# A hand-placed buffer arena that begins at a multiple of 512 bytes instead of 32 bytes below it

### What does this kernel compute?

```python
for i in range(DEPTH):                       # 2
    h = rms_norm(x, norm_mix[i])
    mix = gla_mixer(h, ...) if i % 2 == 0 else fox_mixer(h, ...)
    x = x + mix
    h = rms_norm(x, norm_ffn[i])
    x = x + (jax.nn.silu(h @ w_gate[i]) * (h @ w_up[i])) @ w_down[i]
```

### What does the change do?

`base`, the start of the arena, is rounded up to the next multiple of 512 bytes. It moves by 32 bytes, and with it every buffer placed by `at`. The allocations ahead of it (`xres`, `xt`, `raw`, `w_hi`, `w_lo`, `stage`, ...) stay where they are; no instruction, shape or wait changes.

```diff
-        base = nc.sbuf_base
+        ALIGN = 512
+        base = -(-nc.sbuf_base // ALIGN) * ALIGN
         room = [0]
 
         def at(name, shape, offset, dt=F32):
```

### Where does the old version spend its time?

How to read it: one execution, slowest core, us unless ns; L and a number is a source line. 1 busy time by engine, 2 the same in 40 slices (tenths; PEclk the granted TensorE clock), 3 DMA queues, 4 the chain that set the end, 5 groups by cost and what they waited for, 6 DMA issues and landing times.

```text
span 2408.9 us, 30464 instructions
## 1 busy us (share of the span) xinstructions
PE 2385.8 (99%) x10882; PEld 1966.1 (82%) x10882; DVE 1255.9 (52%) x1210; ACT 1070.5 (44%) x1242; POOL 157.0 (7%) x188
## 2 busy tenths in 40 slices
PE   8999999999999999999999999999999999999999
PEld 6788878888888888888888888888888888888887
DVE  4668555555454544444466565555454455444443
ACT  5544454444444444444444455444444444443332
POOL 2224110000000000000011110000000000000000
PEclk9999999999999999999999999999999999999999
DMA  6454545666666666565778777656666666656664
GB/s 205 132 180 145 158 155 175 193 190 185 192 184 195 187 188 187 186 185 184 186 167 183 173 211 168 155 175 185 190 191 187 189 191 183 193 181 197 196 193 130
DMA packets 228184, 435.39 MB, mean 181 GB/s; under 512 B 17444, under 2 KB 17544, under 8 KB 227992
## 3 DMA queue, kind: packets, MB, share of 16 engines
q1 hardware_dynamic: 223040, 429.97, 62.5%
q0 software_dynamic: 752, 4.21, 0.5%
q10 hardware_dynamic: 4328, 0.37, 0.1%
HBM read 432.38 MB, written 2.11 MB: 180 GB/s over the span
## 4 chain that ended last, share of the span: by engine, by line
PE 98%; DVE 1%; ACT 0%; DMA 0%; issue 0%; POOL 0%; DVEq 0%; ACTq 0%
PE acc L333 31%; PE acc L335 31%; PE acc L334 31%; PE tp L303 2%; PE wk L433 1%; DVE w_lo L888 1%; PE wk L485 0%; PE tp L495 0%; DMA xres<-in_x_dram 0%; PE wk L407 0%; PE wk L345 0%; PE wk L346 0%; PE wk L347 0%; PE wk L513 0%; PE wk L512 0%; PE wk L511 0%
## 5 line engine op out<-in xcount | busy, mean ns | idle before, releaser
L888 DVE TENSOR_TENSOR w_lo<-raw,w_hi 128x1024 fp32r<-128x1024 f32 x816 | 1029.7, 1272 | 903.4 <-ACT w_hi L549 903.3
L549 ACT ACTIVATE w_hi<-raw 128x1024 fp32r<-128x1024 f32 x816 | 861.3, 1060 | 1039.3 <-PE acc L335 974.8
L333 PE MATMUL acc<-w_hi,xt_hi 128*128 128x512 f32 x2304 | 906.5, 393 | 5.6 <-DVE w_lo L888 4.0
L335 PE MATMUL acc<-w_hi,xt_lo 128*128 128x512 f32 x2304 | 898.2, 390 | 0.0
L334 PE MATMUL acc<-w_lo,xt_hi 128*128 128x512 f32 x2304 | 897.7, 390 | 0.0
L333 PEld LDWEIGHTS acc<-w_hi,xt_hi 128*128 128x128 f32 x2304 | 433.2, 188 | 97.4 <-DVE w_lo L888 5.4
L335 PEld LDWEIGHTS acc<-w_hi,xt_lo 128*128 128x128 f32 x2304 | 433.1, 188 | 91.3
L334 PEld LDWEIGHTS acc<-w_lo,xt_hi 128*128 128x128 f32 x2304 | 433.5, 188 | 89.2 <-issue 1.0
L333 PE MATMUL acc<-w_hi,ht_hi 128*128 128x512 f32 x704 | 279.5, 397 | 0.0
L335 PE MATMUL acc<-w_hi,ht_lo 128*128 128x512 f32 x704 | 279.1, 396 | 0.0
L334 PE MATMUL acc<-w_lo,ht_hi 128*128 128x512 f32 x704 | 279.0, 396 | 0.0
(11 more groups left out here) (173 smaller groups left out, 888.9 us busy)
## 6 DMA issues: line engine op xcount, KB each, us to landing
raw<-in_ffn_w_gate_dram SPq DMA_DIRECT2D x176, 512.0 KB, 4.3
raw<-in_ffn_w_up_dram SPq DMA_DIRECT2D x176, 512.0 KB, 4.1
raw<-in_ffn_w_down_dram SPq DMA_DIRECT2D x176, 512.0 KB, 4.5
raw<-in_fox_w_in_dram SPq DMA_DIRECT2D x128, 512.0 KB, 5.6
raw<-in_gla_w_in_dram SPq DMA_DIRECT2D x96, 512.0 KB, 4.1
raw<-in_gla_w_o_dram SPq DMA_DIRECT2D x32, 512.0 KB, 4.3
raw<-in_fox_w_o_dram SPq DMA_DIRECT2D x32, 512.0 KB, 4.3
xres<-in_x_dram SPq DMA_DIRECT2D x4, 512.0 KB, 7.8
```

The costliest lines, as they stand in the source:

```text
L333: pe.matmul(o, xh, wh, start=(k == 0), stop=False)
L335: last = pe.matmul(o, xl, wh, start=False, stop=(k == chunks * KC_CHUNK - 1))
L549: nc.scalar.activation(w_hi[:, slot, :], raw[:, slot, :], ACT.Copy).then_inc(hi_done, 1)
L888: nc.vector.tensor_tensor(w_lo[:, slot, :], raw[:, slot, :], w_hi[:, slot, :].bitcast(F32), ALU.subtract).then_inc(lo_done, 1)
```

### What were the times without the change?

| what | value |
|---|---|
| time, median of 3 runs | 2411.53 us (2409.95 to 2412.83) |
| the profiled execution's span | 2408.9 us |
| TensorE matmul busy (union) | 2385.8 us, 99% |
| VectorE / ScalarE busy | 1255.9 us (52%) / 1070.5 us (44%) |
| chain that ended last | TensorE 98%, VectorE 1% |
| granted TensorE clock, seven stretches of the projections | 1.00 in each |
| matmuls with the stationary operand in xt / ht / yt | 6912 / 2112 / 768 |

### What was expected?

The prediction took TensorE to bound the kernel; removing the straddle from 2880 matmuls at 7.4 ns each saves 21.3 us, with nothing added, from 2411.5 us to 2390.0 us, range 2386.0 to 2397.0.

### Did it help?

About level: a run takes 0.22% less time than it did.

The changed kernel takes 2405.42 us (median of 12 runs, 2404.27 to 2406.43) against 2410.0 us for the kernel before, measured beside it (12 runs, 2409.82 to 2413.07). The ratio is 0.9978, with a 95% interval of 0.9970 to 0.9985: 4.6 us less, where 21.3 us had been forecast.

A forecast was written before the change was run, and what follows sets the result against it.

The forecast's parts named there:

- the price of an arena that doesn't start at a multiple of 512 bytes: Matmuls with ht and yt: stationary rows straddle a boundary, 32 bytes below a multiple of 512, costing 7.4 ns each.
- TensorE sets the time: Whole kernel: TensorE is busy for 99% of the span and makes 98% of the chain that ended last.
- a matmul with ht or yt steps by 234.3 ns against 226.9 with xt: Down projection and GLA output projection against gate and up: the same 128x512 matmul steps 7.4 ns slower.
- 2880 such matmuls lie on the path: Down projections (2112) and GLA output projection (768): each loses 7.4 ns of step, 21.3 us together.
- the attention products: Attention: these move with the arena too, but are few; nothing was counted for them.
- VectorE and ScalarE can feed the faster step: Down and GLA output projections: both engines, about half busy, keep up, as in gate and up at 226.9 ns.
- The rival that the prediction named: Arena: its part of the memory or neighbours' traffic makes the slow step; time stays 2411.5 us; chance of same 0.11.

### Why was the prediction wrong?

The prediction took the slow step of the stages whose stationary operand (the 128 x 128 tile that is loaded before each matmul) lies in the arena, the hand-placed region that starts at `base`, for the price of an arena that doesn't start at a multiple of 512 bytes. It read the slow stages rightly and gave their slowness the wrong cause. That TensorE sets the time, that a matmul with ht or yt steps by 234.3 ns against 226.9 with xt, that 2880 such matmuls lie on the path, that the attention products, which move too, count for little (no stage of theirs moved by 1 us) and that VectorE and ScalarE can feed the faster step: all this held. With the arena moved another 128 bytes on, to the same remainder modulo 512 as the streamed weights, the kernel took 2389.04 us, which is the predicted 2390 with another edit.

The step that failed is "so each 512-byte row of a stationary tile straddles a boundary. I take the 7.4 ns to be the price of that". It took xt, an ordinary allocation, for aligned, without looking at its address. xt begins 128 bytes past a multiple of 512, and so do the weight slots `w_hi` and `w_lo`. The runs showed a different rule: the step is short when the rows of the stationary operand and the weight rows that stream past it start at the same address modulo 256 bytes. The change took the arena from a distance of 96 bytes (480 - 128 = 352, less 256) to one of 128 bytes (0 - 128, plus 256). Both are off:

| distance modulo 256 | stage, kernel | step |
|---|---|---|
| 0 | xt in the kernel before; all stages with everything at multiples of 512 or with the arena at the weights' remainder | 226.7 to 227 ns |
| 0 (256 bytes) | ht, arena 256 bytes off | 226.8 ns |
| 64 | xt, put 64 bytes off | 233.3 ns |
| 96 | ht, yt in the kernel before; xt, put there | 234.3 ns |
| 128 | ht, yt in the changed kernel | 232.4 to 233.3 ns |

So the main cause of the measured outcome is that the change traded a distance that costs 7.5 ns a matmul for one that costs 5.6 to 6.5 ns: 2880 matmuls gained 1.0 to 1.9 ns each, 4.4 us by the trace's steps, 4.6 us by the measured time, and the other 16 us, down to the 2389.04 us with no distance at all, stayed where they were. That the kernel became faster, as forecast, is luck: 128 bytes off happens to cost less than 96. The proof that alignment by itself is worth nothing is a pair of runs: with arena, xt and weights all 128 bytes past a multiple of 512, so that every stationary row straddles one, the time was 2389.04 us, and with one pad ahead of everything, which puts all of them at a multiple, 2389.36 us.

The rival that the prediction named, that the arena's part of the memory or its neighbours' traffic there is slow, was wrong as well: with the arena at the bottom and xt and the weights above it, remainders unchanged, the time was 2410.08 us against 2410.03, and in the kernel before a matmul with ht steps by 234.2 ns even while VectorE, ScalarE and GpSimd are all idle or while no DMA packet is under way, against 234.3 over all. That the rows could be read rightly and the reason still be wrong was not considered, and the range of 2386 to 2397 us was too narrow for a mechanism that no row had shown.

The cause is shown as far as this: the distance between stationary and moving rows modulo 256 bytes sets the step. With `w_lo` put 128 bytes off the stationary operands, which stayed at the remainder of `w_hi`, the kernel took 2436.95 us in place of 2389.04, so the moving side takes part. Other engines' traffic doesn't make the difference: in that run the step with xt is 232.5 ns while VectorE writes `w_lo`, 231.7 while VectorE, ScalarE and GpSimd are all idle and 231.8 while no DMA packet is under way, against 226.8 without the distance. What is left in such steps is TensorE's own work: the weight load, which the trace shows running beside each matmul (188 ns of every 227), and the stream of moving rows. That these two hinder each other in reading is the account that fits, but it is argued: no run had one without the other. What stays open is how: moving `w_lo` also slowed the matmuls that stream `w_hi`, and a clash of only those loads that run beside a `w_lo` matmul had been put at 2408 us. The Trainium skill, in "TensorE: Matmul & The Clock Gate", section "Step-by-step: what each phase is for", says that loading the next tile's weights doesn't steal SBUF read bandwidth from the running matmul. At equal remainders the runs don't contradict it (226.8 ns a step with a load of 188 ns beside it); at the other remainders that were tried the same operands cost 5.6 to 7.5 ns more a matmul, and there the measurement decides.

### What carries over to other kernels?

Where each matmul loads a new stationary operand, give the stationary buffers and the buffers of the moving operand start addresses that agree modulo 256 bytes (inside these buffers the tiles lie multiples of 512 bytes apart); here that was worth 21 us of 2410 (0.9%), and xt put 96 bytes off cost 49 us on the changed kernel's 2405.42. Alignment to a round number did nothing by itself: print the addresses of both operands before blaming one of them. When two stages differ by a few nanoseconds in the same instruction, write down every address difference between them, not only the one that the change removes.

### What was not expected of the hardware?

A step of 226.8 ns grew to as much as 234.3 by the distance of two addresses that TensorE reads, 3.3% of a stage that TensorE fills without a gap, at a granted clock of 0.998 to 0.999 in every run. The cost has no simple order: 64 bytes cost 6.5 ns, 96 cost 7.5, 128 between 5.6 and 6.5, and the last differs between two stages of one kernel with the same addresses (232.4 ns in the first down projection, 233.3 in the second). What chooses between the two was not found out: with xt put 96 bytes off and the arena and the weights left as in the changed kernel, both down projections step by 232.4 ns. Distances under 64 bytes, and those between the ones in the table, were not tried.

The page "TensorE: Matmul & The Clock Gate" of the Trainium skill gives, under "Back-to-back issue gap", N / 2.4 + 2.5 ns for an isolated gap, 216 ns at 512 columns. The shortest step that lasted here, with a weight load for every matmul, was 226.7 ns at a granted clock of 0.998, 11 ns more.
